# Hybrid attention and state-space layer: the last x store and the x loads moved behind a weight load, half of a SiLU moved ahead

**Profile.** The page is one execution under the profiler, slowest core; times in us unless marked ns, Lnnn a source line. Parts: engine busy times, 40 slices in busy tenths (PEclk is TensorE's granted clock), DMA queues, the critical chain, the costliest instruction groups (busy, mean ns, idle before and its releaser), DMA issues.

```text
span 1222.1 us, 16210 instructions
## 1 busy us (share of the span) xinstructions
PE 1204.9 (99%) x5941; PEld 1004.3 (82%) x5941; DVE 849.0 (69%) x1570; ACT 643.5 (53%) x1196; POOL 87.1 (7%) x78
## 2 busy tenths in 40 slices
PE   7999999999999999999999999999999999999998
PEld 6998887888878887888788888888888888888887
DVE  4526898899899988999783633334788888884321
ACT  6615788678786879687866532223423323232210
POOL 1000001400051002400120000000000000000000
PEclk9999999999999999999999999999999999999999
DMA  8612243235412542144319333343232332334240
GB/s 244 164 29 76 70 104 87 52 89 103 111 44 70 113 102 64 52 104 104 104 35 308 122 104 104 104 143 117 68 104 88 102 102 88 104 96 134 98 138 35
DMA packets 230148, 124.65 MB, mean 102 GB/s; under 512 B 85197, under 2 KB 209717, under 8 KB 230069
## 3 DMA queue, kind: packets, MB, share of 16 engines
q1 hardware_dynamic: 228167, 120.40, 35.1%
q10 hardware_dynamic: 1902, 3.21, 0.7%
HBM read 110.99 MB, written 12.58 MB: 101 GB/s over the span
## 4 chain that ended last, share of the span: by engine, by line
PE 91%; DVE 4%; ACT 3%; issue 1%; DMA 1%; ACTq 0%; SPq 0%; DVEq 0%
PE g L681 16%; PE g L683 16%; PE g L682 16%; PE g L744 4%; PE g L746 4%; PE g L745 4%; PE t L674 4%; PE s L881 3%; PE ob L897 3%; PE s L1044 2%; PE s L1042 2%; PE s L1043 2%; PE t L803 1%; PE t L1044 1%; PE g L1044 1%; PE g L1042 1%
## 5 line engine op out<-in xcount | busy, mean ns | idle before, releaser
L1115 ACT ACTIVATE w_high<-wraw 128x1024 fp32r<-128x1024 f32 x175 | 184.4, 1059 | 277.5 <-DMA wraw<-in_ffn_w_up 134.9
L1669 DVE TENSOR_TENSOR w_low<-wraw,w_high 128x1024 fp32r<-128x1024 f32 x174 | 218.4, 1258 | 124.1 <-ACT w_high L1115 121.7
L681 PE MATMUL g<-hT_hi,w_high 128*128 128x512 f32 x360 | 156.5, 435 | 1.2 <-DVE hT_lo L1675 1.2
L683 PE MATMUL g<-hT_hi,w_low 128*128 128x512 f32 x360 | 141.1, 392 | 0.0
L682 PE MATMUL g<-hT_lo,w_high 128*128 128x512 f32 x360 | 140.6, 391 | 0.0
L681 PE MATMUL g<-h2T_hi,w_high 128*128 128x512 f32 x352 | 137.3, 390 | 0.1
L683 PE MATMUL g<-h2T_hi,w_low 128*128 128x512 f32 x352 | 137.0, 389 | 0.0
L682 PE MATMUL g<-h2T_lo,w_high 128*128 128x512 f32 x352 | 137.0, 389 | 0.0
L744 PE MATMUL g<-w_high,hT_hi 128*128 128x512 f32 x224 | 95.2, 425 | 0.0
L746 PE MATMUL g<-w_high,hT_lo 128*128 128x512 f32 x224 | 88.3, 394 | 0.0
L745 PE MATMUL g<-w_low,hT_hi 128*128 128x512 f32 x224 | 87.7, 392 | 0.0
(11 more groups left out here) (352 smaller groups left out, 2511.5 us busy)
## 6 DMA issues: line engine op xcount, KB each, us to landing
wraw<-in_w_in SPq DMA_DIRECT2D x140, 256.0 KB, 3.1
wraw<-in_ffn_w_up SPq DMA_DIRECT2D x88, 256.0 KB, 3.3
wraw<-in_ffn_w_down SPq DMA_DIRECT2D x44, 256.0 KB, 3.0
wraw<-in_w_proj_b SPq DMA_DIRECT2D x32, 256.0 KB, 3.3
yT_lo<-spill SPq DMA_DIRECT2D x6, 1024.0 KB, 9.9
spill<-xraw SPq DMA_DIRECT2D x64, 64.0 KB, 2.6
xcx<-spill SPq DMA_DIRECT2D x8, 512.0 KB, 4.2
wraw<-in_w_proj_a SPq DMA_DIRECT2D x16, 256.0 KB, 3.3
```

The costliest lines, as they stand in the source:

```text
L681: nc.tensor.matmul(gb[par][:, :], w, hi, start=k == 0, stop=False)
L683: return nc.tensor.matmul(gb[par][:, :], wl, hi, start=False, stop=last)
L1115: nc.scalar.activation(whi[slot_of(u)][:, :, :], wraw[u % 2][:, :, :], ACT.Copy).then_inc(w_hi, 1)
L1669: V.tensor_tensor(wlo[slot_of(u)][:, :, :], wraw[u % 2][:, :, :], whi[slot_of(u)][:, :, :].bitcast(F32), ALU.subtract).then_inc(w_lo, 1)
```

**Old kernel.**

| | before |
|---|---|
| time, median of 2 runs | 1224.52 us (1223.92 to 1225.12) |
| profiled execution | 1223.87 us, span 1222.1 us |
| TensorE busy | 1204.9 us (99%) |
| VectorE busy | 849.0 us (69%) |
| ScalarE busy | 643.5 us (53%) |
| GpSimd busy | 87.1 us (7%) |
| granted TensorE clock | 1.0 |
| chain that ended last | TensorE 91%, VectorE 4%, ScalarE 3% |

**Reference program.**

```python
h = rms_norm(x, norm1_w)
q, k_c, v_c, k_s, v_s, k_w, v_w, g_nsa, z, xbc, dt_raw, gate_a, gate_b = split_columns(h @ w_in, IN_SIZES)
y_a = nsa_mixer(q, k_c, v_c, k_s, v_s, k_w, v_w, g_nsa, ...)   # compressed, selected, window softmax
# ssd_mixer:
xbc = silu(causal_depthwise_conv(xbc, conv_w, conv_b))         # x, B, C
y = ssd_chunked(xs, dt, a, bm, cm) + d_skip[:, None] * xs      # chunks of 128 tokens
y = y.reshape(b, s, SSM_D_INNER) * silu(z)
y_b = rms_norm_per_group(y) * norm_w
merged = sigmoid(gate_a) * (y_a @ w_proj_a) + sigmoid(gate_b) * (y_b @ w_proj_b)
x = x + merged @ w_out
x = x + conv_glu_ffn(rms_norm(x, norm2_w), w_up, conv_w, conv_b, w_down)
```

**Modification.** The store of the last x tile (`x_out(g, 3)`) and the loads of x (`x_back(g)`) are issued after the third weights of the group's last four blocks and no longer after the second. In the round n = 6, ScalarE takes the SiLU of the z tiles 0 and 1 ahead of `scale_widest(7)`; behind the rounds it takes that of the tiles 2 and 3 alone.

```diff
@@ SyncE, loads of the last four blocks of a group
                     if q == 0:
                         x_out(g, 1)
                     if q == 1:
                         x_out(g, 2)
+                    if q == 2:
                         x_out(g, 3)
                         x_back(g)
@@ ScalarE, end of round n
                     for q in ROUND_END.get(n, ()):
                         hi(u0 + OQ + q)
+                    if n == 6:
+                        act.wait_ge(g_rel, u0 + OZ + 2)
+                        nc.scalar.activation(zs[:, 0:2, :], zs[:, 0:2, :], ACT.Silu)
                     if n < 7:
                         scale_widest(n + 1)
@@ ScalarE, behind the rounds
                 out_half(3)
                 act.wait_ge(g_rel, u0 + OX)
-                nc.scalar.activation(zs[:, :, :], zs[:, :, :], ACT.Silu).then_inc(z_ready, 1)
+                nc.scalar.activation(zs[:, 2:4, :], zs[:, 2:4, :], ACT.Silu).then_inc(z_ready, 1)
                 am_low(0)
```

**Estimate beforehand.** TensorE, busy 99% of the span, was taken to bound the kernel. Three groups at -0.4 us and -1.0 us for the second group's weights summed to -2.2 us: 1222.4 us predicted, range 1218 to 1228.

**After the run.** The edit cost 0.58% of the run time.

| | before | after |
|---|---|---|
| time, median | 1224.35 us (8 runs) | 1231.17 us (9 runs, 1229.96 to 1233.32) |
| ratio to before | | 1.0058 (95%: 1.0048 to 1.0069) |
| profiled execution, span | 1222.1 us | 1229.2 us |
| TensorE busy | 1204.9 us | 1206.9 us |

The account below looks back on a forecast made before the run.

Parts of the forecast that it names:

- The bound and the stage: TensorE, busy 99%, waits only twice in the changed stage of each group; 5.7 us over four groups can be won.
- The landing of x: Last group: with the weights issued first, x lands at 595.6, where its SiLU began at 595.0; chain starts about 0.5 us late.
- The slack of the B transposes: The transposes of B have 0.9 us of slack before x coming later makes them wait.
- the strongest way to the other side: Stores and loads of x behind the weights take 2 to 3 us longer; B transposes wait some 2 us per group: 1232 us.
- The likeliest case: ScalarE's chain starts about 0.5 us late and ends about 0.45 us early; the kernel takes 1222.4 us.
- The gain of half a z SiLU: Some 0.96 us of z SiLU leaves the ScalarE chain that ends TensorE's two waits, moving ahead of `scale_widest(7)`.
- its two waits: TensorE's waits in each group: for `am_low(0)`, 1.6 us at the longest, and for the turned B tiles, 0.5 us.
- The late probabilities: `scale_widest(7)` comes some 0.75 us late; TensorE's transposes, 0.2 us after it, stall about 0.55 us, which later waits give back.
- The third weights ahead of x: Second group: third weights, 0.77 us late beside the loads of x, are no longer late ahead of them; about 1 us won.

**Why the prediction was wrong.**

**The main cause.** The kernel took 1231.17 us and not 1224.35 because x comes back late. The last x tile's store was moved behind a weight load that VectorE releases late, and everything behind that store is a chain of transfers that wait for one another: the weights' issue, the store's issue and landing, then the loads of x. Against the weights the loads went out 6.67 us later than before (5.28 us behind them and no longer 1.39 ahead): 5.75 us of it is the store's new place in the queue, 0.92 us its slower way behind the weights. With this store alone put back ahead of the weights, and all the rest of the change kept, the kernel took 1222.23 us in place of 1231.17, where the kernel before took 1224.35 to 1224.6. With the moved transfers alone, without the early SiLU, it took 1232.0.

**The bound and the stage: right.** TensorE waits only in this stage of each group, ScalarE's chain set those waits before the change, and at most 5.7 us could be won. That bounds the gain, but not the loss: slack elsewhere can be used up.

**The landing of x: the step that failed.** The forecast put x at 0.9 (weights' issue) + 3.4 (stores and their landing) + 4 (loads) = 8.3 us behind the issue of the third weights, 0.5 us later than its SiLU had begun, and counted that as a price of 0.5 us. Measured in the last group, the issue of the weights took 0.99 us, the stores with their landing 4.29 us (3.37 before, when no weights were ahead of them), and the first SiLU of x began 8.87 us behind the weights' issue and the second 10.19; in the first group it was 9.10 and 11.48 us. Before, the first began 7.73 us behind that issue. So two things were mis-sized: the 3.4 us came from stores that had the DMA engines to themselves, while now half a megabyte of weights was ahead of them, and x was taken as one landing where it is two loads, each with a SiLU that waits for its own. The SiLU of B and C, which stands behind both, began 2.77 us later than before in the first group, and 1.52 us later in the last after the shift of the whole schedule is taken off (604.08 - 596.95 - 5.61 us, the shift being that of the weights' issue).

**The slack of the B transposes: named, but on the wrong side.** They had 0.9 us of slack in three of the four groups, and the strongest way to the other side was put as x landing 2 to 3 us later, with 2 us lost in each group and 1232 us in sum. That is nearly what happened to x and to the time: the second SiLU of x began 1.9 to 3.2 us later than the forecast's 8.3, and the groups lost 2.5, 0.7, 2.4 and 1.5 us, read from the shift of the next group's third weights, or for the last one of the end. But the transposes of B waited only 1.3, 0.3 and 1.2 us, and in the last group too little to be listed (2.8 us in all); the larger new wait, 4.3 us, is that of the states for VectorE, which the forecast did not name. The likeliest case left a margin of 0.9 - 0.5 = 0.4 us for a chain of three transfers and two issues.

**The gain of half a z SiLU: right on ScalarE, not on TensorE.** The z SiLU behind the rounds fell from 1.92 to 1.06 us. But the forecast gave all of it to TensorE, as if nothing but ScalarE stood behind its two waits. The states also need products of VectorE, which with x late is released by the copy ahead of the z SiLU and so gains nothing from a shorter one. With x late, TensorE waits 1.1 us in each group for VectorE, and the early SiLU gave back no more than 0.8 us in all four groups together. With x early (the early SiLU alone) it gave 2.3 us, and there the table load, which the forecast held worthless because x was late, is out of the way too; the states then wait for VectorE's own work, 1.2 us in three of the four groups. A part of these waits is a slower product: before, and with the moved transfers alone, the first of VectorE's products took 0.69 us, and GpSimd's product on x, which waits for TensorE's decay sums, began 0.56 to 0.63 us behind its start. With the early SiLU GpSimd begins 0.2 to 0.5 us ahead of it in every group with such a wait, and VectorE's product takes 1.30 to 1.38 us. That the two go together is shown in all these groups; no run changes GpSimd's place alone.

**The late probabilities: right, and oversized.** A stall of 0.55 us a group was forecast at the transposes of round 7, as the scaling of the probabilities ahead of them comes 0.75 us late and they begin 0.2 us after it. Against the issue of the third weights it came 0.77 us late; but the transposes had begun 0.42 us after its end, so there was more slack than was read. After the change they began 0.63 us after the product ahead of them (594.75 against 594.12), where before the change the step was 0.24: 0.4 us. The chain that ended last doesn't pass through this stall.

**The third weights ahead of x: right, but hidden by the loss.** In the second group they had come 0.77 us late beside the loads of x, and ahead of them they didn't; 1 us was counted as won. ScalarE then waited 2.32 us for x in the same place, so it shows only as a smaller loss: the second group lost 0.7 us, and the last one, with much the same waits for x (2.07 us), lost 1.5. That these 0.8 us are the term is a reading of the two groups, and no run tests it alone.

The forecast's own sum, 1224.52 - 2.2, gives 1222.3 us and not 1222.4, which changes nothing.

A load that reads what a store writes has to wait for the store's own semaphore. The Trainium skill says so on the page "DMA: Bandwidth & Descriptors", section "Two DMAs through the same engine are not ordered": the queue's order is no substitute. No run here leaves the wait out. The trace shows what that wait costs here: 2.67 us from the last store's issue to its landing, on the chain that ended last.

**What to carry to other kernels.**

Before a transfer is moved down a queue that issues in order, follow what depends on it to its last use: a store that is read back is a round trip, and here one of 256 KB in each of four groups, behind one weight load, cost 8.9 us in sum, while the loads behind the same weights cost nothing. Size each link from transfers that ran in the company that the new place has, and ask for every half that is waited for separately. When the work of one of two engines ahead of a wait is shortened, look at the other one's chain before the gain is counted.

**What was not expected of the hardware.**

A table load with one SiLU behind it and then only copies until x cost its 1.28 us and nothing more: the copies ran on as before (0.70 to 0.73 us for `scale_widest`), and the early SiLU needed no second load, as the SiLUs of x, B, C and z found the table in place. And the loads of x took much longer when they were issued right behind the weights, with the last store ahead of both: 5.9 us from issue to landing in the median against 4.2 before. It cost no time, since they still landed about when ScalarE was free (0.6 us of waits over all groups).
